# Weight blocks of a streaming encoder kept in DRAM as rounded copies in partition order

**Profile.** The page is one execution under the profiler, slowest core; times in us unless marked ns, Lnnn a source line. Parts: engine busy times, 40 slices in busy tenths (PEclk is TensorE's granted clock), DMA queues, the critical chain, the costliest instruction groups (busy, mean ns, idle before and its releaser), DMA issues.

```text
span 1264.2 us, 20552 instructions; the slowest of 8 cores (1244.1 to 1264.2 us)
## 1 busy us (share of the span) xinstructions
PE 1076.8 (85%) x6748; PEld 534.0 (42%) x6748; DVE 627.7 (50%) x918; ACT 684.2 (54%) x1519; POOL 108.0 (9%) x126
## 2 busy tenths in 40 slices
PE   3959874679977789999988899999897999989987
PEld 1435532234445334444454344444454444434433
DVE  2363866623629751525388652545287633351103
ACT  3443675456557755362368764644278664526333
POOL 2020000000100000010100111010000010111100
PEclk9969966898989899999999999999998999999989
DMA  9999543452897459759978879799995589899992
GB/s 179 193 138 149 88 92 75 67 117 34 112 219 172 75 91 159 122 100 176 197 134 201 125 129 160 158 148 185 185 213 136 89 128 156 116 173 206 175 157 74
DMA packets 152679, 177.02 MB, mean 140 GB/s; under 512 B 20514, under 2 KB 138192, under 8 KB 152544
## 3 DMA queue, kind: packets, MB, share of 16 engines
q0 software_dynamic: 122048, 119.73, 66.5%
q1 hardware_dynamic: 30528, 55.98, 15.1%
HBM read 274.11 MB, written 21.23 MB: 234 GB/s over the span
## 4 chain that ended last, share of the span: by engine, by line
PE 51%; DMA 14%; ACT 12%; DVE 12%; issue 10%; SPq 1%; ACTq 0%; DVEq 0%; POOL 0%; POOLq 0%
PE p_PB L828 12%; PE p_PB L1080 10%; PE p_PA L834 9%; PE p_PA L828 9%; DMA s_ring<-w_in 6%; DMA s_ring<-wup 5%; DVE s_slab L1561 2%; ACT s_junk L1135 2%; ACT s_P L1235 2%; PE p_PA L948 2%; PE p_PT L891 1%; ACT s_junk L1334 1%; DVE s_xnb L1444 1%; DMA s_xs<-y 1%; PE p_PA L987 1%
## 5 line engine op out<-in xcount | busy, mean ns | idle before, releaser
L828 PE MATMUL p_PB<-s_hnB,s_ring 128*128 128x512 bf16 (+1 forms) x1088 | 248.7, 383 | 9.8 <-DMA s_ring<-wup 6.1
L1080 PE MATMUL p_PB<-s_ring,s_hid 128*128 128x512 bf16 x896 | 208.5, 387 | 6.4 <-ACT s_hid L1370 5.2
L828 PEld LDWEIGHTS p_PB<-s_hnB,s_ring 128*128 128x128 bf16 x1088 | 106.9, 100 | 132.1 <-issue 24.2
L1712 DVE TENSOR_TENSOR s_acc<-s_acc,p_PB 128x512 f32<-128x512 f32 x84 | 56.9, 684 | 194.4 <-PE p_PB L1080 194.2
L828 PE MATMUL p_PA<-s_UV,s_ring 128*128 128x512 bf16 x640 | 147.9, 393 | 5.3 <-DMA s_ring<-w_in 3.4
L1368 ACT ACTIVATE s_tCB<-p_PB 128x512 f32<-128x512 f32 (+1 forms) x160 | 82.1, 513 | 119.2 <-PE p_PB L828 114.2
L1080 PEld LDWEIGHTS p_PB<-s_ring,s_hid 128*128 128x128 bf16 x896 | 87.7, 100 | 112.8 <-issue 16.9
L834 PE MATMUL p_PA<-s_ring,s_mixT 128*128 128x512 bf16 x512 | 118.8, 388 | 3.7 <-DVE s_mixT L1653 1.8
L828 PEld LDWEIGHTS p_PA<-s_UV,s_ring 128*128 128x128 bf16 x640 | 63.7, 101 | 86.2 <-issue 17.9
L1561 DVE TENSOR_TENSOR s_slab<-s_same,s_wph 128x1152 bf16<-128x1152 bf16 x64 | 84.5, 1351 | 21.3 <-PE p_PA L987 21.3
L948 PE MATMUL p_PA<-s_UV,s_KR 128*128 128x256 bf16 x320 | 62.8, 297 | 35.0 <-ACT s_P L1235 14.9
(11 more groups left out here) (243 smaller groups left out, 1428.1 us busy)
## 6 DMA issues: line engine op xcount, KB each, us to landing
s_ring<-wup POOLq DMA_DIRECT2D x32, 1024.0 KB, 19.7
s_ring<-wdn POOLq DMA_DIRECT2D x32, 1024.0 KB, 19.0
s_ring<-w_in POOLq DMA_DIRECT2D x20, 1024.0 KB, 23.8
s_xt<-xh SPq DMA_DIRECT2D x16, 512.0 KB, 11.1
s_ring<-w_out POOLq DMA_DIRECT2D x8, 1024.0 KB, 10.9
s_ring<-wq POOLq DMA_DIRECT2D x8, 1024.0 KB, 11.7
s_ring<-wo POOLq DMA_DIRECT2D x8, 1024.0 KB, 11.5
y<-s_acc SPq DMA_DIRECT2D x14, 512.0 KB, 8.2
```

Source lines behind the costliest of these rows:

```text
L828: m = mm(out[:, 0:n], lhsT=w[:, kc, oc * 128:(oc + 1) * 128], rhs=src[:, kc, c0:c0 + n], start=(kc == 0), stop=(kc == 7))
L1080: m = mm(out[0:r, :], lhsT=hidden(g)[:, (8 * c + kc) % 12, ti * 128:ti * 128 + r], rhs=w[:, kc, :], start=(kc == 0 and (c == 0 or not whol ...
L1712: tt(out=a, in0=a, in1=PB.of["dn", g, c, half, ti][0:r, :], op=ALU.add).then_inc(*up("acc", g, c, half, ti))
```

**Timings so far.**

| what | value |
|---|---|
| time, median of 3 runs | 1262.62 us (1260.24 to 1263.12) |
| the profiled execution's own time | 1265.23 us |
| its span, slowest core (cores: 1244.1 to 1264.2) | 1264.2 us |
| TensorE (PE) busy | 1076.8 us, 85% |
| ScalarE, VectorE busy | 684.2 us, 627.7 us |
| GpSimd (POOL) busy | 108.0 us |
| HBM read, written (profiled core) | 274.11 MB, 21.23 MB |

**Task.**

```python
def rms_norm(x, g): ...            # over 1024 columns, in f32

# xp (16384, 1024); xs (8, 16, 1024) goes through the same steps with its caches
q, k, v, u = in_proj(rms_norm(xp, g_mix_pre), w_in)      # w_in (1024, 2560), u = ga * sigmoid(gb)
a = band_attn_prompt(q, k, v, att_rel_bias)              # 8 heads x 64, chunks of 64, 9 chunks of keys
c = conv_branch(u_ext, w_dw, b_dw, conv_ln_g, conv_ln_b) # width 31, 512 channels
xp = xp + rms_norm(merge_out(a, c, g_attn_out, g_conv_out, w_out), g_mix_post)   # w_out (1024, 1024)
mk, mv = mem_kv(mem_prompt, g_mem_kv, w_mem_k, w_mem_v)  # 256 memory tokens
xp = xp + rms_norm(mem_attn(rms_norm(xp, g_mem_pre), mk, mv, w_mem_q, w_mem_o), g_mem_post)
xp = xp + rms_norm(sq_relu_mlp(rms_norm(xp, g_ffn_pre), w_ffn_up, w_ffn_down), g_ffn_post)  # 1024 -> 4096 -> 1024
```

**Modification.** A block that more groups need is stored once from its ring slot into a tensor in DRAM, as bf16 with each partition's 4096 values in one piece. Blocks of w_in and of the MLP are stored from the load of group 1 and those of w_out, wq and wo from the load of group 0; later groups load the copy. That makes 27 stores and 60 loads from copies. The store is issued on GpSimd's queue, after GpSimd has waited for the block's landing: when the load two places later has been issued, or earlier if the slot is needed. TURNS is another table as well, for PE, ACT, DVE and SP.

```diff
 TURNS = {
-    "PE": [(0, 113), (1, 2), (0, 4), (1, 2), (0, 1), (3, 2), (0, 1), (1, 2), (0, 1), (3, 1), (0, 1), (1, 2), (0, 1),
+    "PE": [(0, 7), (2, 51), (0, 107), (1, 2), (0, 3), (1, 3), (0, 1), (3, 2), (0, 1), (1, 1), (0, 1), (3, 1), (0, 1),
...
+def keep_at(w):
+
+    return EARLY if w in ("q", "k", "v", "ga", "gb") or w[:2] in ("dn", "up") else 0
+
+
+def source_of(g, w):
+
+    return "weights" if g == "m" or g <= keep_at(w) else "copy"
+
+
+def kept(g, w):
+
+    return g == keep_at(w)
...
-    loads, used = [], [0] * NSLOT
+    loads, used, holds = [], [0] * NSLOT, [None] * NSLOT
     for b in sorted(first, key=lambda x: (first[x], x[1])):
         free.sort(key=lambda x: x[:2])
         _, n, released = free.pop(0)
+        if holds[n] and kept(*holds[n]):
+            used[n] += 1
         loads.append((b, n, used[n], released))
         used[n] += 1
+        holds[n] = b
         free.append((PLACE[last[b]], n, last[b]))
...
+    copies = nc.dram_tensor("copies", [len(SAVED), 128, 4096], BF16, kind="Internal").ap()
+    copy_of = {w: copies[n] for n, (_, w) in enumerate(SAVED)}
...
+            pending = []
+
+            def keep(entry):
+
+                pending.remove(entry)
+                (g, w), n, turn, _ = entry
+                pool.wait_ge(ring_sem[n], 16 * (turn + 1))
+                load(out=copy_of[w], in_=ring[n][:].rearrange("p a b -> p (a b)")).then_inc(ring_sem[n], 16)
+
             def weights(blocks):
-                for (g, w), n, turn, released in blocks:
+                for entry in blocks:
+                    (g, w), n, turn, released = entry
+                    for held in [x for x in pending if x[1] == n]:
+                        keep(held)
                     if released:
                         pool.wait_ge(*at(released[0] + "_ps", *released[1:]))
-                    load(out=ring[n][:], in_=block_source(w)).then_inc(ring_sem[n], 16)
+                    if turn:
+                        pool.wait_ge(ring_sem[n], 16 * turn)
+                    if source_of(g, w) == "copy":
+                        load(out=ring[n][:].rearrange("p a b -> p (a b)"), in_=copy_of[w]).then_inc(ring_sem[n], 16)
+                    else:
+                        load(out=ring[n][:], in_=block_source(w)).then_inc(ring_sem[n], 16)
+                    if kept(g, w):
+                        pending.append(entry)
+                    for held in [x for x in pending if BLOCKS.index(x) + 2 <= BLOCKS.index(entry)]:
+                        keep(held)
```

More of the change, by code:

```diff
@@ L345 @@
 TURNS = {
[29 rows of a table removed]
-    "ACT": [(0, 118), (3, 1), (0, 3), (3, 2), (0, 2), (3, 2), (0, 6), (3, 1), (0, 5), (3, 2), (0, 8), (3, 1), (0, 1),
[20 rows of a table removed]
-    "DVE": [(0, 42), (1, 1), (0, 18), (1, 1), (0, 48), (1, 2), (0, 9), (1, 10), (0, 12), (1, 2), (0, 5), (1, 1),
[22 rows of a table removed]
[29 rows of a table added]
+    "ACT": [(0, 6), (1, 20), (2, 3), (0, 112), (3, 1), (0, 3), (3, 2), (0, 2), (3, 2), (0, 6), (3, 1), (0, 6), (3, 2),
[21 rows of a table added]
+    "DVE": [(2, 3), (3, 12), (0, 43), (1, 1), (0, 28), (1, 1), (0, 38), (1, 2), (0, 18), (1, 10), (0, 5), (1, 2),
[22 rows of a table added]
 }
@@ L477 @@
 SLOT = {b: (n, turn) for b, n, turn, _ in BLOCKS}
+SAVED = [b for b, _, _, _ in BLOCKS if kept(*b)]
+COPIED = [b for b, _, _, _ in BLOCKS if source_of(*b) == "copy"]
 def previous(step, name, *end):
```

**Predicted.** In the stages that take the copies, the prediction took TensorE, not transfers, to bound the kernel. Ring waits -8 us, lighter traffic -2, store waits +3 and a neutral order sum to -7 us: 1256 us, from 1244 to 1269.

**Effect.** The kernel needs nearly the same time, 0.47% less.

| | kernel before | kernel changed |
|---|---|---|
| median of 20 runs | 1265.8 us | 1258.82 us |
| lowest run | 1260.13 us | 1254.98 us |
| profiled execution's own time | 1265.23 us | 1265.23 us |
| its cores, lowest and highest span | 1244.1, 1264.2 us | 1246.2, 1264.2 us |
| HBM read, written (profiled core) | 274.11, 21.23 MB | 211.20, 49.54 MB |

The ratio of the times is 0.9953, 95% interval 0.9936 to 0.9970: some 6 us faster. In some runs the cores of one die had a lower granted clock and took longer; the ratios leave such runs out. The profiled execution of the changed kernel was longer than its median: its cores 6 and 7 had a mean granted clock of 0.919 and 0.920, against 0.936 to 0.940 on the other six. The difference lies between 400 and 600 us (0.83 and 0.84, the others 0.93 to 0.95).

A forecast was written before the change was run, and what follows sets the result against it.

The forecast's parts named there:

- Waits for ring blocks after 840 us go: -8 us: After 840 us, about 8 us of TensorE's waits for wup, w_in and wdn weight blocks should go: -8 us.
- New waits from the stores in group 1: +3 us: In group 1, which takes 21 of the 27 added 1 MB stores, the stores cost new waits: +3 us.
- 45 us of DMA time to spare: In group 1, sixteen stores of about 3.5 us take 56 us of DMA time, with some 45 us to spare.
- Lighter traffic for residual and output transfers: -2 us: Residual and output transfers meet lighter traffic: -2 us.
- A copy loads in 3 to 4 us, so the share falls from 0.95 to 0.6: In groups 2 and 3, copy loads take 3 to 4 us; the DMA share falls from about 0.95 to about 0.6.
- The order of turns is neutral: The new order of turns was taken as neutral, plus or minus 5 us.
- group 1 becomes bound by its transfers, 15 us lost, 8 back: Group 1 becomes transfer-bound; TensorE loses 15 us there, gets 8 back later: 1270 us; chance of slower 0.28.
- The prediction's 0.11 us: In the weight blocks' queue, each 1 KB piece takes 0.11 us, about 7 us of all sixteen engines per block.

**Why the prediction was right in its sum and wrong in its terms.**

The forecast was 1256 us, from 1244 to 1269, with faster at 0.58. Measured were 1258.82 us and a ratio of 0.9953 (0.9936 to 0.9970). The forecast was 7 us less than before, and some 6 us less was measured. Direction and size came out by luck: two terms that were both far too small, the gain of the lighter loads and the cost of the stores, nearly cancelled.

**The main cause.** Later groups load blocks that are already rounded to bf16 and half as large, and so the last stage no longer waits for weights. From the 100th of the 112 weight loads to the end the changed kernel takes 125.8 us where it took 138.7. With a single store and all 60 loads from one copy the kernel took 0.9821 of the time of before, 23 us less (on the mean core 17.7); with all 27 stores it is 0.9953. So the stores give most of the gain back. With the new order of turns alone it was 1.0016, and with the copies but the old order 0.9934, so the copies carry the gain.

**"Waits for ring blocks after 840 us go: -8 us."** The mechanism held, the size did not. From the 100th weight load to the end the changed kernel takes 125.8 us against 138.7 (means of eight cores), 12.9 us less. TensorE's waits for weight blocks after 1000 us were 7.6 us a core (6.4 for up blocks of the MLP, 1.2 for down blocks) and are 0 now. The clock is an added cost: after a wait of 3.17 us sixteen matmuls took 5.30 us in place of 3.62, and the mean granted clock after 1000 us went from 0.98 to 0.99. A mean of 0.97 in a stretch is time at the lower level, 1.2 GHz, mixed with 2.4 GHz. (The Trainium skill, "TensorE: Matmul & The Clock Gate", Part 1, calls the slow clock the default that activity releases; the trace agrees: on core 4 the granted clock was 0.97 and 0.94 in stretches with the waits of 3.17 and 6.60 us, and 1.00 in both stretches without them.) The prediction counted the wait and not what follows it. And it read the waits on one core, whose waits for weight blocks over the span were 10.5 us, where the eight cores have 5.0 to 14.8: from the 100th load to the end the cores of before took 135.2 to 143.0 us, those of the changed kernel 125.6 to 125.9.

**"New waits from the stores in group 1: +3 us."** This is the step that failed. The 26 stores beyond the first cost 1.3%, 17 us (13 to 20 by the intervals), and the first one some us more near the start. Three places show in the traces. First, in group 0 the first store, which leaves near 148 us, delays a small output behind it. Waits of ScalarE, changed kernel, core 2:

```profile
ACT s_tCB L1173 <- DMA mko<-s_tCB: 3.0, 1, 3.0
```

As a mean of the eight cores that wait is 3.9 us, with the new order alone 0.6, and with the single store 3.6. By the 16th load (235.6 us with the new order alone, 239.5 changed) some 4 us are lost. The single store loses most of them too, 239.0, so they are the first store's and no part of the 17 us. Second, GpSimd is held. It stores only when the block has landed, and reloads a slot only when the store has landed. GpSimd in the changed kernel, core 6, in order of time:

```profile
855.77 0.53 POOL L1918 DMA_DIRECT2D s_ring<-copies  x1 [1.91 <-DMA copies<-s_ring]
862.52 0.54 POOL L1906 DMA_DIRECT2D copies<-s_ring  x1 [6.22 <-DMA s_ring<-wdn]
869.11 0.90 POOL L1920 DMA_DIRECT2D s_ring<-wdn  x1 [6.05 <-DMA copies<-s_ring]
874.62 0.69 POOL L1918 DMA_DIRECT2D s_ring<-copies  x1 [4.61 <-DMA copies<-s_ring]
883.48 0.53 POOL L1918 DMA_DIRECT2D s_ring<-copies  x1 [8.16 <-DMA copies<-s_ring]
```

From 780 to 905 us it stands still for 44 of the 125 us in this way (mean of eight cores), and with the single store for none. The last down block of group 1 leaves at 869.11 us, and TensorE pays for it:

```profile
894.24 6.13 PE L1104 MATMUL p_PB<-s_ring,s_hid 128*128 128x512 bf16 x15 [4.37 <-DMA s_ring<-wdn]
```

Third, the traffic itself. The prediction reckoned 45 us of DMA time to spare beside the stores of group 1's MLP blocks. The trace of before has less: from 610 to 900 us, where these blocks are loaded, the share is 0.93 to 0.97, which leaves about 14 us (an estimate). With all stores and every load from the f32 weights the kernel took 1305.58 us, 36 us over the order alone, with waits for weight blocks at 30.8 us a core. That run has both more traffic and more waits of GpSimd, so it refutes the room for the stores, and not which of the two is short. How much of the 17 us is traffic and how much GpSimd's held queue stays open.

**"Lighter traffic for residual and output transfers: -2 us."** Not seen on TensorE's path. Its wait for the convolution's rows grew from 4.5 to 6.8 us a core. It was 5.3 with the new order alone, 6.0 with the single store and 9.1 with all stores and no load from a copy, so it grew with the stores.

**"A copy loads in 3 to 4 us, so the share falls from 0.95 to 0.6."** The price held: after 1000 us, where this queue carries copies alone, a copy took 2.9 to 3.2 us of all sixteen engines (worked out from the queue's share of 33.5 to 36.0% over 250 us and its 28 to 30 copies). The share came out on both sides of the forecast: after 1000 us it fell from 0.88 to 0.42, but from 560 to 900 us, with the stores of group 1, only from 0.98 to 0.90.

**"The order of turns is neutral."** Held: 1.0016 (1.0000 to 1.0032) with it alone.

**The rival, "group 1 becomes bound by its transfers, 15 us lost, 8 back".** Its loss was nearly right: at the 100th load the changed kernel stood 12.3 us behind (9.3 without the two cores whose granted clock was lower between 400 and 600 us), and the kernel with the copies and the old order 14.1. It came out faster because more came back than 8 us: 12.9 us on the mean core, and more on the slow ones. With the copies and the old order the slowest core gained 8.8 us and the mean core 4.8. The difference, a narrower spread, was not forecast at all.

**The pieces.** The prediction left open what makes a copy cheap. With the copies in 1 KB pieces the ratio was 0.9945, and with those pieces set apart in DRAM 0.9954. The partition order and the 8 KB pieces brought nothing to the kernel's time that can be measured. They shorten GpSimd's issue from 882 to 531 ns and the time to landing from about 7.7 to 6.6 us. The prediction's 0.11 us is the time of a packet of an f32 block, not of a piece as such: a copy in 1024 pieces moves in 256 packets, and the share of the queue was then 57.3%, near the 54.2% with 8 KB pieces. Whether half the bytes, no rounding on the way or the fewer packets make a copy cheap stays open.

**What to carry to other kernels.**

Storing a rounded copy pays only by the reuse that is left after the store: here 60 loads gained 23 us, and 26 stores gave back 17. Two ways to pay less follow from it but were not tried: place such stores where the DMA share is low, and do not let the queue that loads the next block wait for them. A transfer-heavy stage in which the compute engine hardly waits may still have no room for more: here 27 stores that nothing read cost 36 us. And price a short wait of TensorE with the slow clock behind it, and on the slowest core, not on the mean one.

**What was not expected of the hardware.**

- A packet is not a piece. An f32 block rounded on the way went out in 1024 packets of 1 KB, a bf16 copy with the same 1024 pieces in 256 packets of 4 KB, and in 8 KB pieces in 128 packets.
- A 1 MB store from the ring took longer to land than the load of a copy of the same size: 7.8 us at least and 12.3 to 15.6 at the median, against 4.9 and 6.1 to 7.2 (all cores of the changed kernel). The stores ran in fuller stretches than the copies' loads, so part of the distance can be the traffic beside them.
- One store of 1 MB near 149 us, with a DMA share of 0.62 to 0.66 around it, went with a 16th load at 239.0 us in place of 235.6 (mean of eight cores; the two kernels were profiled on different chips, and on the chip of the 235.6 two kernels with stores had 239.5 and 238.8).
- Where the weights no longer come late, the cores become alike: from the 100th load to the end each of 40 cores in five kernels took 125.1 to 126.0 us, and each of 24 cores in three kernels that load f32 blocks there 135.2 to 146.5.
